# Five prompt blocks of 256, 512, 512, 512 and 256 rows in place of four of 512, interleaved by tables

### Which function is being tuned?

```
h = rmsnorm(x)                                     # 1024 columns
u = h @ w_in                                       # HGRN2 2048 | RWKV-7 1792 | gates 2048 columns
o_a = hgrn2(u_a)     # q, f, i, g; gated linear recurrence, 4 heads, state 128x128, chunks of 64 rows
o_b = rwkv7(u_b)     # token shift, data-dependent decay, delta-rule state, 8 heads, state 64x64
x = x + (sigmoid(g_a) * (o_a @ w_a_out) + sigmoid(g_b) * (o_b @ w_b_out)) @ w_out
x = x + relu(rmsnorm(x) @ w_up)^2 @ w_down         # 4096 wide
y = rmsnorm(x)                                     # plus the states after the last row
```

### What was edited?

The prompt is cut into five blocks of 2, 4, 4, 4 and 2 tiles. There are four periods with a dense part beside a branch in place of three: 256 dense rows beside a branch of 512, twice 512 beside 512, and 512 beside a branch of 256. At the end 256 dense rows run together with the sample's. The weights are streamed once more. The buffers of a block keep their places, sized for 512 rows, and a block of 256 uses a part of each. The constant rates of interleaving are gone. Tables of digits say how many dense steps, sample steps or chain steps are taken before each step of the main generator, on every engine alike; whatever is left of the dense part runs at the end of its period.

```diff
-NBLK = 4
-SAMPLE = 4
+BLOCK_TILES = (2, 4, 4, 4, 2)
+NBLK = len(BLOCK_TILES)
+SAMPLE = NBLK
...
-GR = [Group(b, 512, [4 * b + i for i in range(4)], 128, 64, 8, 2, 5, False) for b in range(4)] + [Group(4, 64, [16], 64, 4, 16, 1, 1, True)]
+FIRST_TILE = [sum(BLOCK_TILES[:b]) for b in range(NBLK)]
+GR = [Group(b, 128 * nt, [FIRST_TILE[b] + i for i in range(nt)], 128, 64, 2 * nt, 2, 5, False) for b, nt in enumerate(BLOCK_TILES)] + [Group(SAMPLE, 64, [16], 64, 4, 16, 1, 1, True)]
...
-def beside(main, extra, rate, behind=0):
-
-    credit = 0.0
-    for k, _ in enumerate(main):
-        if k >= behind:
-            credit += rate
-        while credit >= 1.0:
+def woven(main, extra, counts):
+
+    *before, after = map(int, counts)
+    main = to_end(main)
+    for n in before:
+        for _ in range(n):
             next(extra, None)
-            credit -= 1.0
-    for _ in extra:
+            yield
+        next(main)
+        yield
+    for _ in range(after):
+        next(extra, None)
+        yield
+
+
+SAMPLE_STEPS = ("001000000002201000000000010027032201", "021000010000000100101010002000014002", "190012001520112022000210030111000302", "406")
+DENSE_PARTS = {
+    1: ("001210000200200010012010000100010010", "102012012020320003002000000005110100", "000000000000101010010100000000101001", "300000010010000001000100100000000011", "1010000100010030201190"),
...
+    4: ("060000313000100010001011032010100501", "010111101033041005121111111001201011", "012011011001002101001112201010101201", "0316"),
+}
+CHAIN_STEPS = (
+    ("3011010100000000",),
+    ("0012000100010200", "0102011101000000", "1000011100120000"),
+    ("0100211010000010", "0033001000000000", "1111100001000100"),
+    ("0111100010011000", "1121010000000001", "1011010010010001"),
+    ("0110010101020000",),
+)
...
-def first_period(norm, hgrn, h1, rwkv, a, s):
-
-
-    for _ in together(norm(a), norm(s)):
-        pass
-    ha, hs = hgrn(a), hgrn(s)
-    for _ in together(itertools.islice(ha, HGRN_PROJECTIONS), itertools.islice(hs, HGRN_PROJECTIONS)):
-        pass
-    beside(itertools.chain(ha, h1(a)), hs, STATE_RATE, STATE_BEHIND)
-    beside(rwkv(a), itertools.chain(h1(s), rwkv(s)), RWKV_RATE)
-
-
-def run_period(branch, dense, gates):
-
-
-    credit, parts = 0.0, itertools.chain(dense, gates)
-    for room in branch:
-        credit += (room or 1.0) * DENSE_PER_PART
-        while credit >= 1.0:
-            next(parts, None)
-            credit -= 1.0
-    for _ in dense:
+    for _ in beside:
         pass
...
     for b in range(1, NBLK):
-        parts = itertools.chain(early, dense(g[b - 1]))
-        early = gates(g[b])
-        run_period(branch(g[b]), parts, early)
+        parts, early, ahead = to_end(dense(g[b - 1])), to_end(gates(g[b])), early
+        for _ in woven(branch(g[b]), itertools.chain(ahead, parts, early), "".join(DENSE_PARTS[b])):
+            pass
+        for _ in parts:
+            pass
...
-                for i in range(1, 4):
-                    yield from together(pe_chain(e, g, i - 1), pe_tile(e, g, i))
-                yield from pe_chain(e, g, 3)
-            yield 2.0
+                for i in range(1, len(g.tiles)):
+                    yield from woven(pe_tile(e, g, i), to_end(pe_chain(e, g, i - 1)), CHAIN_STEPS[g.id][i - 1])
+                yield from pe_chain(e, g, len(g.tiles) - 1)
+            yield
...
-        tile_steps = lambda g: (None, None, None, 0) if g.is_s else range(4)
+        tile_steps = lambda g: (*(None,) * (BLOCK_TILES[-1] - 1), 0) if g.is_s else range(len(g.tiles))
```

More of the change, by code:

```diff
@@ L223, in run_period, with to_end @@
-def run_period(branch, dense, gates):
-    credit, parts = 0.0, itertools.chain(dense, gates)
-    for room in branch:
-        credit += (room or 1.0) * DENSE_PER_PART
-        while credit >= 1.0:
-            next(parts, None)
-            credit -= 1.0
-    for _ in dense:
+            yield
+def to_end(steps):
+    yield from steps
+    yield
[4 more added lines that the diff above has]
+        for _ in range(n):
+            next(extra, None)
+            yield
[3 more added lines that the diff above has]
+        next(extra, None)
+        yield
@@ L233, in run_period, with first_period @@
+CHAIN_STEPS = (
[5 more added lines that the diff above has]
+)
+def first_period(branch, a, s):
+    beside = to_end(branch(s))
+    for _ in woven(branch(a), beside, "".join(SAMPLE_STEPS)):
+        pass
+    for _ in beside:
         pass
@@ L335, in hgrn_buffers @@
             B, A = SimpleBuffers(), Arena(arx, XA)
[L336 to L339, removed]
+            full = 512
+            wide = lambda a: v4(a)[:, :, 0:n]
+            row = lambda m: A.f32(m)[:, 0:n]
+            B.qtT, B.ktT = wide(A.bf(4 * full)), wide(A.bf(4 * full))
+            B.tf = wide(A.f32(4 * full))
+            B.qs, B.gs = four(row, full), four(row, full)
+            B.lg = two(row, full)
             B.v_tm, B.kt_tm = four(A.bf, 512), four(A.bf, 512)
             B.att = [v4(A.bf(512)) for _ in range(2)]
-            B.o = v4(A.f32(4 * n))
+            B.o = wide(A.f32(4 * full))
             B.rs8 = A.f32(512)
@@ L345, in hgrn_buffers @@
             start = A.off
-            B.Ei, B.kf = two(A.f32, n), two(A.f32, n)
+            B.Ei, B.kf = two(row, full), two(row, full)
             A = Arena(arx, XA, start)
@@ L380, in sample_hgrn_buffers @@
             return B
-        HB = [hgrn_buffers(512)] * 4 + [sample_hgrn_buffers(64)]
+        HB = [hgrn_buffers(g.n) for g in GR[:NBLK]] + [sample_hgrn_buffers(64)]
         heads = lambda a: a.rearrange("p (h c) -> p h c", h=8)
@@ L392, in tile_buffers, with key_buffers @@
             return t
[L394 to L397, removed]
+        def key_buffers(B, A, n, full):
+            row = lambda m: A.f32(m)[:, 0:n]
+            B.xk = four(row, full)
+            B.sgw, B.aa, B.Gt, B.km, B.xr, B.av = (two(row, full) for _ in range(6))
+            B.kkn, B.rn8 = row(full), row(full)
             B.kk2 = [a.bitcast(BF16)[:, 0:n] for a in (*B.Gt, *B.km)]
@@ L400, in key_buffers, with post_buffers @@
             B.mixed = lambda jb: B.xr[jb % 2] if jb < 4 else B.xk[jb - 4] if jb < 8 else B.av[jb % 2]
-        def post_buffers(B, A, n):
-            B.ysq, B.yn, B.t2 = two(A.f32, n), four(A.f32, n), four(A.f32, n)
-            B.rstd8 = A.f32(n)
+        def post_buffers(B, A, n, full):
+            row = lambda m: A.f32(m)[:, 0:n]
+            B.ysq, B.yn, B.t2 = two(row, full), four(row, full), four(row, full)
+            B.rstd8 = row(full)
         def rwkv_buffers(n):
             B, A = SimpleBuffers(), Arena(arx, XA)
-            B.at, B.rt, B.bt, B.kt, B.pT, B.vT = (v4(A.bf(4 * n)) for _ in range(6))
-            B.twa, B.sgd = A.bf(n), A.bf(n)
+            full = 512
+            wide = lambda a: v4(a)[:, :, 0:n]
+            B.at, B.rt, B.bt, B.kt, B.pT, B.vT = (wide(A.bf(4 * full)) for _ in range(6))
+            B.twa, B.sgd = A.bf(full)[:, 0:n], A.bf(full)[:, 0:n]
             B.Xb, B.Ub = heads(A.bf(512)), heads(A.bf(512))
-            B.gC = v4(A.f32(32))
+            B.gC = v4(A.f32(32))[:, :, 0:n // 64]
             start = A.off
-            key_buffers(B, A, n)
+            key_buffers(B, A, n, full)
             A = Arena(arx, XA, start)
-            B.y_sb = v4(A.f32(4 * n))
+            B.y_sb = wide(A.f32(4 * full))
             over = A.off
@@ L420, in rwkv_buffers @@
             B.R = heads(A.bf(512))
-            post_buffers(B, Arena(arx, XA, over), n)
+            B.state_out = Arena(arx, XA, over).f32(512)
+            post_buffers(B, Arena(arx, XA, over), n, full)
             return B
@@ L428, in sample_rwkv_buffers @@
             start = A.off
-            key_buffers(B, A, n)
+            key_buffers(B, A, n, n)
             A = Arena(ary, 2048, start)
             B.y_sb = v4(A.f32(4 * n))
-            post_buffers(B, A, n)
+            post_buffers(B, A, n, n)
             A = Arena(HT1, 2048)
@@ L450, in sample_rwkv_buffers @@
             return B
-        RB = [rwkv_buffers(512)] * 4 + [sample_rwkv_buffers(64)]
+        RB = [rwkv_buffers(g.n) for g in GR[:NBLK]] + [sample_rwkv_buffers(64)]
         Y = SimpleBuffers()
@@ L571, in sp @@
             e.dma_start(out=pv[:, 0:NPV], in_=pv_d).then_inc(*land("pv"))
-            for i in range(4):
+            for i in range(BLOCK_TILES[0]):
                 e.dma_start(out=N.xin[i][:], in_=xp[i * 128:(i + 1) * 128, :]).then_inc(*land(f"xfirst{i}"))
@@ L664, in pool @@
                 if b == 0:
-                    e.wait_ge(*on("v_mm", 0, 3))
+                    e.wait_ge(*on("v_mm", 0, BLOCK_TILES[0] - 1))
+                    e.wait_ge(*on("v_mm", SAMPLE, 0))
                     e.wait_ge(*on("kept3"))
@@ L687, in pool @@
             pool_y_out(e, GR[SAMPLE])
-            for i in range(4):
+            for i in range(BLOCK_TILES[-1]):
                 e.wait_ge(*on(f"o_y{i}", NBLK - 1))
@@ L882, in pe_h1 @@
                 project(i)
-                yield 0.8
```

(27 more changed lines are left out.)

83 lines of the change are left out of this document (42 added, 41 removed).

### What does the profiler show before the change?

One profiled execution on the slowest core, in us unless ns is written; L12 is line 12 of the kernel. 1 busy time (PEld: TensorE's weight loads), 2 busy tenths in 40 slices (PEclk: granted clock), 3 DMA queues, 4 the chain that ended last, 5 costly groups with the idle time before them and its releaser, 6 DMA issues.

```text
span 1787.4 us, 33556 instructions; the slowest of 8 cores (1761.9 to 1787.4 us)
## 1 busy us (share of the span) xinstructions
PE 1474.6 (83%) x13424; PEld 737.9 (41%) x13424; DVE 843.7 (47%) x1517; ACT 743.5 (42%) x1360; POOL 47.5 (3%) x92
## 2 busy tenths in 40 slices
PE   3667576788979788998888899988877899998996
PEld 2322466643434344534333454333333454344442
DVE  2466752434264834443468344334566344443232
ACT  3635545124365433344666334346374233323121
POOL 1000000000000000010000000010000000000000
PEclk9777555568988899999989899989989999898998
DMA  9966701145983457553322122235211122261331
GB/s 204 191 186 144 189 26 20 25 124 145 208 200 96 140 114 188 152 186 118 130 94 96 48 96 96 83 136 173 92 71 48 57 111 72 99 247 71 119 142 53
DMA packets 60837, 214.15 MB, mean 120 GB/s; under 512 B 20624, under 2 KB 29200, under 8 KB 44176
## 3 DMA queue, kind: packets, MB, share of 16 engines
q1 hardware_dynamic: 44384, 126.19, 20.7%
q0 software_dynamic: 12272, 58.56, 15.7%
q10 hardware_dynamic: 4032, 27.26, 4.5%
HBM read 198.13 MB, written 48.44 MB: 138 GB/s over the span
## 4 chain that ended last, share of the span: by engine, by line
PE 63%; DVE 14%; ACT 12%; issue 7%; DMA 3%; ACTq 0%; SPq 0%; DVEq 0%; POOL 0%; POOLq 0%
PE ps L1253 14%; PE ps L1237 11%; PE ps L764 5%; PE ps L1161 4%; PE ps L878 4%; PE ps L1215 3%; PE ps L1204 2%; PE ps L975 1%; PE ps L1106 1%; PE ps L951 1%; PE ps L1052 1%; PE ps L856 1%; DMA sb_xring<-wbfx 1%; PE ps L1041 1%; PE ps L847 1%
## 5 line engine op out<-in xcount | busy, mean ns | idle before, releaser
L1237 PE MATMUL ps<-sb_hT,sb_yring 128*128 128x512 bf16 x1024 | 258.1, 398 | 2.7 <-DVE sb_arx L1796 1.8
L1253 PE MATMUL ps<-sb_yring,sb_ary 128*128 128x512 bf16 x1024 | 246.7, 390 | 4.9 <-DVE sb_arx L1796 4.8
L1936 DVE TENSOR_TENSOR sb_ary<-sb_ary 128x512 bf16<-128x512 f32 x128 | 87.9, 689 | 159.2 <-ACT sb_ary L1591 159.2
L1591 ACT ACTIVATE sb_ary<-ps 128x512 f32<-128x512 f32 x128 | 76.0, 596 | 195.1 <-PE ps L1237 194.8
L1253 PEld LDWEIGHTS ps<-sb_yring,sb_ary 128*128 128x128 bf16 x1024 | 95.6, 99 | 121.2 <-issue 23.6
L1237 PEld LDWEIGHTS ps<-sb_hT,sb_yring 128*128 128x128 bf16 x1024 | 94.7, 102 | 118.9 <-issue 31.9
L1161 PE MATMUL ps<-sb_hT,sb_yring 128*128 128x512 bf16 x512 | 129.0, 402 | 6.7 <-DMA sb_yring<-wbf 2.5
L1910 DVE SCALAR_TENSOR_TENSOR sb_ary<-sb_ary,ps 128x512 f32<-128x512 f32 x64 | 43.9, 687 | 155.8 <-PE ps L1204 144.9
L1947 DVE TENSOR_TENSOR sb_ary<-sb_ary,ps 128x512 f32<-128x512 f32 x64 | 43.9, 687 | 138.4 <-PE ps L1253 138.4
L1796 DVE TENSOR_TENSOR sb_arx<-ps,sb_arx 128x512 bf16<-128x512 f32 x80 | 55.0, 687 | 81.1 <-PE ps L975 80.7
L764 PE MATMUL ps<-sb_hT,sb_xring 128*128 128x512 bf16 x352 | 86.3, 391 | 7.5 <-ACT sb_hT L1283 3.9
(11 more groups left out here) (414 smaller groups left out, 2468.4 us busy)
## 6 DMA issues: line engine op xcount, KB each, us to landing
sb_yring<-wbf SPq DMA_DIRECT2D x54, 1024.0 KB, 4.9
sb_xring<-wbfx ACTq DMA_DIRECT2D x24, 1024.0 KB, 5.7
sb_yring<-wy POOLq DMA_DIRECT2D x18, 1024.0 KB, 11.5
wbf<-sb_yring SPq DMA_DIRECT2D x18, 1024.0 KB, 5.1
sb_yring<-wbf SPq DMA_DIRECT2D x24, 768.0 KB, 6.3
sb_ary<-xp POOLq DMA_DIRECT2D x16, 512.0 KB, 5.8
y_p<-sb_ary POOLq DMA_DIRECT2D x16, 512.0 KB, 4.9
sb_yring<-wy POOLq DMA_DIRECT2D x8, 768.0 KB, 9.0
```

The lines of the kernel that those rows point to most:

```text
L1237: m = e.matmul(p, wu[:, k, (fb % 4) * 128:(fb % 4 + 1) * 128], h[:, k, 0:n], start=k == 0, stop=k == 7)
L1253: m = e.matmul(p, M.aT[:, k, i * 128:i * 128 + r], wd[k // 8][:, k % 8, :], start=k == 0, stop=k == 15)
L1591: e.activation(M.rl[s % 2][:, 0:n], pst[next(bank)][:, 0:n], AF.Relu)._wait_ge(*on("up_mm", b, s)).then_inc(*inc("rl", b, s))
L1936: e.tensor_tensor(M.aT[:, s % 16, 0:n], rl, rl, ALU.mult)._wait_ge(*on("rl", b, s)).then_inc(*inc("aT", b, s))
```

### How long did it take before?

| | before |
|---|---|
| median of 3 runs | 1792.23 us (1789.19 to 1854.36) |
| span of the profiled execution, slowest core | 1787.4 us |
| spans of the eight cores | 1761.9 to 1787.4 us |
| PE busy | 1474.6 us, 83% of the span |
| DVE busy | 843.7 us, 47% |
| ACT busy | 743.5 us, 42% |
| PE in the chain that ended last | 63% of the span |
| bytes moved by DMA | 214.15 MB |

### What was expected?

The prediction took TensorE to bound the middle, where a dense part fills each branch's gaps. First stretch 310, middle 1295 and tail 150 us summed to 1755 us, 8 times in 10 between 1690 and 1825 us.

### What happened to the run time?

The kernel now needs 1.8% less time.

The changed kernel takes 1758.36 us (1751.83 to 1759.03, 4 runs) against 1791.39 us before; the ratio is 0.9821, 95% interval 0.9801 to 0.9841, so 1.8% less time. The prediction was 1755 us.

The account below looks back on a forecast made before the run.

Parts of the forecast that it names:

- the range that had the largest chance: Whole kernel: faster by over 2%, chance 0.46, against 0.37 for within 2% and 0.17 for slower by over 2%.
- The tables: Middle: placing dense parts singly, and chain steps too, was counted on for a density near 0.90, giving 1295 us.
- The total: Whole kernel: 1755 us, 8 times in 10 between 1690 and 1825 us.
- three terms: First stretch about 310 us, middle 1165/0.90 = 1295 us, tail 150 us, summed to 1755 us.
- At the old density of 0.87 nothing is won.: Middle: at the old density it would take 1340 us, making the total 1797 us, nothing won.
- What a moved row costs: First stretch falls from 410 to about 310 us, tail by about 90 us; middle's busy time grows from 990 to 1155.
- A matmul of 256 columns: 137 ns, 11 over half of 512 columns; some 14 us over 1300 matmuls, two thirds in the middle.
- The rival: Period 1, squeezed from 380 to about 270 us, becomes bound by weights; density 0.87, total 1835 us; no own chance.
- TensorE bounds this stretch: Old kernel's middle, 410 to 1550 us: TensorE sets the time, busy for 990 of 1140 us at clock 0.92.

### Why was the prediction right, and where its steps were not?

The forecast time, 1755 us, was met at 1758 us by luck: the forecast took the new cut of the rows for neutral and the tables for a small gain, and both were wrong by about the same amount. It was just over 2% faster than before, the range that had the largest chance (0.46); the measured 1.8% lies just inside the next one, within 2% (0.37).

Three names are used below: the first stretch has no dense part beside its branches, the middle is the periods with one (period 1 is the first of them, with 256 dense rows beside a branch of 512), and the tail is dense work alone.

The main cause of the measured 1.8% is the interleaving by tables; the new cut of the rows works against it. The four corners:

| | constant rates, by turns | tables |
|---|---|---|
| four blocks of 512 | 1791 us | 1724 us |
| five blocks, 256 at both ends | 1867 us | 1758 us |

The tables save 67 us with the old cut and 108 us with the new one; the cut costs 76 us with the old interleaving and 35 us with the tables. In the second row the table for the first period is included, which accounts for 11 of the 108 us (334 against 323 us). The constant rates were set once for the new cut, and the tables were made for it, so 76 and 35 us are what the cut costs with these, not the least that it can cost.

Point by point:

- **The total**, 1755 us, was measured as 1758 us, and its three terms are near what the slowest core shows: first stretch 310 us forecast, 323 measured; middle 1295 and 1278; tail 150 and 155.
- **"At the old density of 0.87 nothing is won."** Density is the share of the middle in which PE is busy. This step failed. It took the cut to be neutral (1797 us), by giving the old share of busy time to a middle that had been changed. With the cut alone the kernel took 1867 us. Of the missing 70 us 67 are found in three places: 24 in the first stretch (334 us, not 310), 34 in the middle (1374, not 1340) and 9 in the tail (156, not 147). In that run PE was busy for 0.76 of period 1 and, on a core whose trace is complete, for 1165 of 1375 us in the whole middle: 0.85, not 0.87. The 1165 us of work were forecast to the microsecond; the share was not. The period with 256 dense rows beside a branch of 512 took 330 us there, and one with 512 beside a branch of 256 took 280 us: 610 us together, where 1.5 full periods of 382 us would be 573.
- **What a moved row costs.** The 256 rows taken out of the first stretch and out of the tail gave back 76 + 78 = 154 us in the run with the cut alone. One sixth more of the old middle is 1143/6 = 191 us even without the 37 us of the uneven periods. The prediction had 100 + 87 us coming back for these rows. Without a partner they were cheaper to keep than that: the start and the sample's own work stay in the first stretch, and the tail, where PE was 88% busy already, keeps all of the sample's matmuls.
- **The tables.** The prediction gave them a rise of density from 0.87 to 0.90, 45 us. The density of the middle did come out at 0.90 (1152 busy us of 1278), but from the 0.85 of the cut, so the tables gave 108 us in all, 96 of them in the middle (1374 to 1278 us). Two errors of opposite sign met, by luck: the cost of the cut was under by 70 us and the gain of the tables by some 65. The total alone would not have shown either.
- **Which table.** With the dense digits spread evenly the kernel took 1900 us, with the chain digits spread evenly 1788 us. Both sets of places count: spread evenly, either one takes away the whole gain over the kernel before.
- **A matmul of 256 columns** was put at 137 ns; it costs 155 ns, against 117 ns for half of a 512-column one. Over 1336 of them 18 ns is at most 24 us, and half of them lie in the middle, not the two thirds that were forecast. This is small beside the rest: busy time in all rose by only 8 us, as matmuls of 512 columns got cheaper at the same time, from 252 to 233 ns on the up projection's line.
- **The rival**, that period 1 would be bound by the weights at 1835 us, had the right place and the wrong cause. (The 1835 us are the 1797 us of above and 38 more that no sum gives.) Period 1 did stay long, 327 us and not about 270. But with the loads of 22 of its 26 weight pieces halved it still took 319 us, and with 35 us of its dense matmuls left out 323 us. The places of the steps moved it more: up to the end of its branch it took 330 us with the tables, 352 us with constant rates and 365 us with evenly spread dense steps. So neither the weight stream nor the amount of matmul work sets it. That it is the waits of the 512-row branch, for which 256 dense rows are too little filling, is argued from this: with the tables, twice the dense rows beside a branch of 512 took only 12 and 16 us longer (339 and 343 us), or 8 and 36 us if the periods are cut at the ends of the branches.
- **"TensorE bounds this stretch"** was too simple for a full period as well. PE is busy for 0.94 of a period with 512 dense rows beside 512 (the third), yet with 38 us of its matmuls left out the period was 12 us shorter on one core and 14 on another. A high busy share did not mean that the time follows the work.

What stays open: which of the branch's waits sets period 1; in which period the tables gain how much, since that changes with where a period is cut; and how fast the old cut could be with digits made for it, since those of the run at 1724 us were made for the new one.

### What carries over to other kernels?

When a change has two parts, a total that agrees with the forecast says little about either; run the corners. Making the stretches shorter in which one kind of work runs alone pays only if the stretch that takes up the rows has room at the old price: compare what the rows cost where they are (here 154 us) with what one more mixed period costs (here 231 us, with constant rates), uneven periods included. A table of periods depends on where they are cut: check by the number of instructions in a window that the work in it is the same, before its length is compared. And where engines run a fixed order, the places of the filling work can be worth more than its amount: the same steps in other places moved this kernel between 1758 and 1900 us.

### What did the runs show of the hardware?

Where work was taken away, the granted clock fell. With the up projection of one block cut to an eighth, the clock of the period that holds its dense part fell from 0.80 to 0.75, and with that of another block cut to three eighths, from 0.95 to 0.91 (on a second core from 0.81 to 0.76 and from 0.96 to 0.94); the windows' means mix TensorE's two levels, 1.2 and 2.4 GHz. So dense filling work seems to help the small matmuls of the branch as well, by the clock; that was not measured by itself. The Trainium skill (TensorE: Matmul & The Clock Gate, "Part 1: The HAM clock gate") says that the engine's clock is gated by how busy it has lately been; by that rule, the trace agrees: less work, lower clock, in both periods.

Halving the columns of a matmul does not halve its cost: 155 ns at 256 columns against 233 ns at 512, both on the up projection's line, in stretches of different clock. In the tail alone, at a mean clock of 0.92, it is 34.5/256 = 135 ns, against 29.6/130 = 228 ns for the down projection's matmuls of 512 columns:

```profile
L1258 PE MATMUL ps<-sb_hT,sb_yring 128*128 128x256 bf16 x256 | 34.5, 280 | 1.1 <-ACT sb_hT L1606 0.9 <-issue 0.2
L1274 PE MATMUL ps<-sb_yring,sb_ary 128*128 128x512 bf16 x130 | 29.6, 379 | 0.0
```
